# Two edits to a hybrid mixer kernel on eight cores: the output gate's silu split over ScalarE and VectorE, and one convolution-matrix load moved in SyncE's queue

## Chip, cores and metric

The kernel runs on one Trainium2 chip, on all 8 of its cores at once; no core talks to another. The time is device microseconds (us) from start to end on the slowest core. An engine here is TensorE (PE), VectorE (DVE), ScalarE (ACT), GpSimd (POOL) or SyncE (SP), which only issues DMAs.

## What is computed

Two layers of a backbone: norm, four token mixers fed by one input projection, gates that merge them, an output projection, and a SwiGLU feed-forward part. Each core holds 2048 tokens of 1024 channels. What matters here is mixer B, a gated linear recurrence in chunks, and mixer A, a convolution of width 31:

```python
o = o_fw + flip(o_bw)                                   # mixer B
o = o * lax.rsqrt(jnp.mean(o * o, axis=-1, keepdims=True) + EPS)
o = o.reshape(B, L, W_B).astype(q.dtype) * norm_g * jax.nn.silu(g_out)
u = a_val * jax.nn.sigmoid(a_gate)                      # mixer A
u = along_grid(lambda t: depthwise_conv(t, p["conv_a_w"]), u, rows, vertical=False)
```

The gate is silu(g) = g * sigmoid(g). Mixer B also has a forget gate, a sigmoid followed by a logarithm, a cumulative sum (the scan) and two exponentials.

## The kernel before, in words

The mixer stage of a layer is a software pipeline of steps s = -2 to 17, written out by hand in each engine's program (`pe_step` L1055, `act_step` L1309, `dve_step` L1655, `pool_step` L2051). An engine works strictly in the order of its program and waits on semaphores. There are 16 jobs J: two halves of the heads, two directions of the scan, four quarters of 512 tokens. In step s the jobs are in five states (`stages`, L1050): f = s+2 (forget gate projected, sigmoid L1344, logarithm L1351), a = s+1 (exponentials L1320 and L1326, keys), b = s (transposed keys L1334, states L1481, scores), c = s-1 (output) and d = s-2 (output normalised and gated). Only the jobs with J % 8 >= 4 are the second direction of their tokens (`second`); 8 of 16 jobs, so 16 in both layers. For them alone the output gate is projected, in step J+1 as c (`pe_G`), its silu is taken by ScalarE at the end of that step (L1379), and in step J+2, as d, the sum of squares (`pe_OS`), its Ln and Exp (L1359, L1361) and VectorE's products L1722 and L1727 follow. L1727 reads the silu `sgl`.

PE's order in a step: F of job f, the transpose of job b, filler 0, KV of b, output of c, scores of b, OS of d, Q of a, filler 1, G of c, filler 2. The fillers carry mixer A's convolution (blocks v = 0 to 7 at filler slots 13, 15, 16, 18, 19, 21, 22, 24, where slot n = 3s+i-3, so blocks 0 to 7 stand in steps 5 to 9), its statistics (`AS`), and from step 9 on mixer C. DVE's order: the two products of job a (L1665, L1673), states of b, the sum of c, k of f, filler 0, PT of b, qp and qt of a (L1708, L1712), scan of f (L1717), products of d, fillers 1 and 2. In layer 0 VectorE and GpSimd also build the convolution matrices (L1514) in the fillers; layer 1 loads them ready-made.

Projections share PSUM banks 0, 1 and at times 2. `pe_bank` takes the one used longest ago and waits for the event that frees what it held; for a G bank that is the signal `osilu`. While the convolution runs (slots 13 to 24) bank 2 is its own, and only 0 and 1 rotate. Worked through, the bank of G is next taken by: OS in step 6; F, the first matmul of the step, in steps 7, 8 and 9; Q in step 14; OS in steps 15 and 16; in both layers.

ScalarE's functions lie in tables; a load of a table stands in the trace as ACT_TABLE_LOAD under the line of the instruction that needs it.

SyncE's program (L2214) issues, in this order around the change: after state 5 the stores and loads of mixer A's first half; after state 7 `sp_wg_in(0)` and `sp_a_in(0)` (L2160); then at states 9, 11, 13, 15 the matrices v = 2; 3; 4, 5; 6, 7. `sp_a_in(0)` stores the second half of the input to HBM, loads matrix v = 1, and issues eight loads `pu<-ub` (L2177) that block 4 and later need. `sp_wg_in` (L2189) does nothing in layer 0. In layer 1 it waits until its buffer is free: for v = 2 until convolution block 0 has been computed (`wg_free`, L1518). Convolution block v waits for its matrix.

Of the kernel before, what the change touches and what calls it, by code (L numbers as in the profile page):

```python
# [7 lines left out]
AF = mybir.ActivationFunctionType  # L8
ALU = mybir.AluOpType
# [11 lines left out]
           d=2560, merge=2816)  # L21
# [36 lines left out]
def apx(base, free):  # L58
    return bass.AP(base.tensor, base.offset, [list(base.ap[0])] + [list(f) for f in free])
# [108 lines left out]
def make_cat(inp):  # L168
# [3 lines left out]
    for c in range(8):  # L172
        for a in range(16):
# [24 lines left out]
A_BUILD = {9: (0, 1), 10: (2, 3), 12: (4, 5), 13: (6, 7), 14: (8, 9), 15: (10, 11), 16: (12, 13), 17: (14, 15, 16, 17), 18: (18, 19), 19: (20, 21),  # L198
           20: (22, 23, 24, 25), 21: (26, 27), 22: (28, 29), 23: (30, 31)}
A_LN, A_TN, A_SILU = 26, 29, 43  # L200
WG_AT = {9: (2,), 11: (3,), 13: (4, 5), 15: (6, 7)}
MODS = list(zip(range(4, 12), ((1, 0), (3, 0), (6, 1), (10, 0), (11, 2), (13, 0), (14, 2), (16, 0))))
C_IN = {25: (0, 0), 26: (0, 1), 29: (0, 2), 32: (0, 3), 35: (1, 0), 37: (1, 1), 40: (1, 2), 43: (1, 3)}
C_CONV = {28: (0, 0), 31: (0, 1), 33: (0, 2), 34: (0, 3), 38: (1, 0), 41: (1, 1), 44: (1, 2), 46: (1, 3)}
# [6 lines left out]
SIGNALS = ("cs", "lb0", "lb1", "lb2", "lb3", "modmm", "mod", "am", "af",  # L211
           "sq_act", "sq_pool", "sq_dve", "stat", "ln", "rstd", "nt", "h_act", "h_pool",
           "pf", "sig", "k", "lnf", "scan", "e1", "em", "pq", "qp", "qt", "kp32", "kp", "kh", "kn", "tr", "khT", "zv", "vtm",
           "decay", "e1t", "kv", "st", "sb", "zero", "ones", "score", "pt", "out", "oacc", "oadd",
           "osq", "osum", "oln", "orec", "pg", "osilu", "of", "ob",
           "zag", "asig", "zav", "au", "auhi", "aulo", "apad", "halo", "tabh", "tabl", "wgp", "wgd", "cmm", "aev",
           "accb", "sq2", "acq", "asum", "amean", "avar0", "avar", "aln", "ars", "at0", "at1", "ua",
           "cw", "cpad", "zcc", "ccp", "zcx", "cu", "c1", "zcb", "uc",
# [5 lines left out]
def second(J):  # L224
    return J % 8 >= 4
# [17 lines left out]
def mod_place(l, s, i):  # L243
    return [(l, b) for b, at in MODS if at == (s, i)]
# [1064 lines left out]
def act_step(K, l, s):  # L1309
    act, S = K.act, K.S  # L1310
    f, a, b, c, d = stages(s)
    if s < 2:
        x_free(K, act, l, s + 2)
    if a is not None:
        act.wait_ge(S["scan"], (l, a))
        if a >= 2:
            act.wait_ge(S["kh"], (l, a - 2))
            act.wait_ge(S["qp"], (l, a - 2))
            act.wait_ge(S["e1t"], (l, a - 2))
        act.e.activation(out=K.e1[a % 2][:], in_=K.sg_t[a % 2][:], func=AF.Exp).then_inc(*S["e1"].up((l, a)))  # L1320
        act.wait_ge(S["scan"], (l, a))
        if a >= 2:
            act.wait_ge(S["kh"], (l, a - 2))
            act.wait_ge(S["kp"], (l, a - 2))
            act.wait_ge(S["kn"], (l, a - 2))
        act.e.activation(out=K.em_t[a % 2][:], in_=K.sg_t[a % 2][:], func=AF.Exp, scale=-1.0).then_inc(*S["em"].up((l, a)))  # L1326
    if l == 0 and s < 1:
        act_squares(K, (0, "m"), s + 3)
    if b is not None:
        act.wait_ge(S["tr"], (l, b))  # L1330
        if b >= 2:
            act.wait_ge(S["kv"], (l, b - 2))
        o = 512 * (b % 2)
        act.e.activation(out=K.khT[b % 2][:].rearrange("p a b -> p (a b)"), in_=K.pst[:, o:o + 512], func=AF.Copy).then_inc(*S["khT"].up((l, b)))  # L1334
    if d is not None and second(d):
        act.wait_ge(S["oadd"], (l, d))
        if d != 4:
            act.wait_ge(S["osum"], (l, d - 1 if d != 12 else 7))
        act.e.activation(out=K.sqb[:], in_=K.o_acc[:, GS[JOBS[d][2]]], func=AF.Square).then_inc(*S["osq"].up((l, d)))
    if f is not None:  # L1340
        act.wait_ge(S["pf"], (l, f))
        if f >= 2:
            act.wait_ge(S["em"], (l, f - 2))
        act.e.activation(out=K.sg_t[f % 2][:], in_=K.ps[K.bank[("F", l, f)]][:], func=AF.Sigmoid).then_inc(*S["sig"].up((l, f)))  # L1344
    act_fill(K, l, s, 0)
    if f is not None:
        p, dr, g = JOBS[f]
        act.wait_ge(S["sig"], (l, f))
        if f:
            act.wait_ge(S["scan"], (l, f - 1))  # L1350
        act.e.activation(out=K.lf_t[:], in_=K.sg_t[f % 2][:], func=AF.Ln, scale=K.omlt[:, l, dr * 2 + p:dr * 2 + p + 1],  # L1351
                         bias=K.lbt[:, l, dr * 2 + p:dr * 2 + p + 1]).then_inc(*S["lnf"].up((l, f)))
    if l == 0 and s < 1:
        act_rstd(K, (0, "m"), s + 3)
    if d is not None and second(d):
        act.wait_ge(S["osum"], (l, d))
        if d != 4:
            act.wait_ge(S["ob"], (l, d - 1 if d != 12 else 7))
        act.e.activation(out=K.r_t[:], in_=K.ps[K.bank[("OS", l, d)]][:], func=AF.Ln, bias=mp(K, "epsD"), scale=1.0 / 64).then_inc(*S["oln"].up((l, d)))  # L1359
        act.wait_ge(S["oln"], (l, d))  # L1360
        act.e.activation(out=K.r_t[:], in_=K.r_t[:], func=AF.Exp, scale=-0.5).then_inc(*S["orec"].up((l, d)))  # L1361
    if c is not None and not second(c):
        act.wait_ge(S["out"], (l, c))
        if c >= 8:
            act.wait_ge(S["of"], (l, [i for i in range(4, 8) if JOBS[i][2] == JOBS[c][2]][0]))
        act.e.activation(out=K.o_acc[:, GS[JOBS[c][2]]], in_=K.ps[6][:], func=AF.Copy).then_inc(*S["oacc"].up((l, c)))
    if a is not None:
        act.wait_ge(S["kp32"], (l, a))
        act.wait_ge(S["zero"], l)
        if a >= 2:  # L1370
            act.wait_ge(S["score"], (l, a - 2, 1))
            act.wait_ge(S["score"], (l, a - 2, 0))
        act.e.activation(out=key_blocks(K.keys[a % 2], JOBS[a][1], -1), in_=source_blocks(K.em_t[a % 2], 0, 0), func=AF.Copy).then_inc(*S["kp"].up((l, a)))
    act_fill(K, l, s, 1)
    if c is not None and second(c):
        act.wait_ge(S["pg"], (l, c))
        if c not in (4, 5):
            act.wait_ge(S["ob"], (l, {12: 6, 13: 7}.get(c, c - 2)))
        act.e.activation(out=K.sgl[c % 2][:], in_=K.ps[K.bank[("G", l, c)]][:], func=AF.Silu).then_inc(*S["osilu"].up((l, c)))  # L1379
    if f is not None and f < 4:  # L1380
        for i in (2 * f, 2 * f + 1):
            act.wait_ge(S["zv"], (l, i))
            act.e.activation(out=K.v_tm[:, 2 * i:2 * i + 2, :].rearrange("p a b -> p (a b)"), in_=K.ps[K.bank[("V", l, i)]][:], func=AF.Copy).then_inc(
                *S["vtm"].up((l, i)))
    if l == 0 and s < 1:
        act_affines(K, (0, "m"), s + 3)
    act_fill(K, l, s, 2)
# [267 lines left out]
def dve_step(K, l, s):  # L1655
    dve, S = K.dve, K.S
# [3 lines left out]
    if a is not None:  # L1660
        dr = JOBS[a][1]
        endc = 31 if dr == 0 else 0
        dve.wait_ge(S["em"], (l, a))
        dve.wait_ge(S["k"], (l, a))
        dve.e.tensor_tensor(out=K.em_t[a % 2][:], in0=K.em_t[a % 2][:], in1=K.k_t[a % 2][:], op=ALU.mult).then_inc(*S["kp32"].up((l, a)))  # L1665
        dve.wait_ge(S["kp32"], (l, a))
        dve.wait_ge(S["e1"], (l, a))
        dve.wait_ge(S["zero"], l)
        if a >= 2:
            dve.wait_ge(S["tr"], (l, a - 2))  # L1670
            dve.wait_ge(S["score"], (l, a - 2, 0))
            dve.wait_ge(S["score"], (l, a - 2, 1))
        dve.e.tensor_tensor(out=key_blocks(K.keys[a % 2], dr, 0), in0=source_blocks(K.em_t[a % 2], dr, 0),  # L1673
                            in1=apx(K.e1[a % 2][:, endc:endc + 1], [[128, 4], [32, 4], [0, 32]]), op=ALU.mult).then_inc(*S["kh"].up((l, a)))
    for mb in mod_place(l, s, 0):
        dve_mod(K, *mb, K.bank[("mod",) + mb])
    if l == 0 and s < 1:
# [274 lines left out]
def pool_tables(K, l, J):  # L1952
# [15 lines left out]
    gp.wait_ge(S["decay"], (l, J, 3))  # L1968
    c0 = 3 if dr else 0
    gp.e.tensor_tensor(out=K.dec[J % 2][:], in0=apx(t[:, 4, c0:c0 + 1], [[4, 4]]), in1=mp(K, "keepB" if dr else "keepF"), op=ALU.mult).then_inc(*S["decay"].up((l, J, 4)))  # L1970
    gp.wait_ge(S["ones"], l)
    if J:
        gp.wait_ge(S["qt"], (l, J - 1))
    first = apx(t[:, 3, 3:4], [[4, 4], [-16, 4], [0, 32]]) if dr else apx(t[:, 0, 0:1], [[4, 4], [16, 4], [0, 32]])
# [70 lines left out]
def pool_ones(K, l):  # L2045
    gp, S = K.gp, K.S
    for t in K.T:
        gp.e.memset(t[:, 0, :], 1.0).then_inc(*S["ones"].up(l))


def pool_step(K, l, s):  # L2051
# [108 lines left out]
def sp_a_in(K, l, ch):  # L2160

    sp, S = K.sp, K.S
    sp.wait_ge(S["halo"], (l, 3 if ch else 7))
    for hl in range(2):
        dst = bass.AP(K.ub_d.tensor, K.ub_d[ch, 0:1, 0:1].offset + hl * 24576, [[49152, 16], [3072, 8], [1, 3072]])
        sp.e.dma_start(out=dst, in_=K.stg[:, ch, hl].rearrange("p a b -> p (a b)")).then_inc(*S[f"ust{ch}"].up((l, hl)))
    diag_free(K, sp, l)
    if l == 0:
        sp.wait_ge(S["tabl"], (l, 0))
    sp.wait_ge(S["aulo"], (l, 3 if ch else 7))  # L2170
    sp.wait_ge(S[f"ust{ch}"], (l, 1))
    if ch == 0:
        sp_wg_in(K, l, 1)
    for c in range(8):
        src = bass.AP(K.ub_d.tensor, K.ub_d[ch, 0:1, 0:1].offset + c * 3072, [[192, 16], [24576, 32], [1, 192]])
        dst = apx(K.pu[16 * c:16 * c + 16, 1 - ch, 0, 0, 0:1], [[192, 32], [1, 192]])
        sp.e.dma_start(out=dst, in_=src).then_inc(*S[f"uld{ch}"].up((l, c)))  # L2177
# [157 lines left out]
```

## Time and profile before

| | us |
|---|---|
| three runs | 2360.88, 2454.07, 2503.51 |
| their median | 2454.07 |
| the profiled execution | 2357.88 |
| its span on the slowest core (core 7) | 2356.7 |
| PE, DVE, ACT, POOL busy on it | 2117.4, 1147.4, 788.3, 894.6 |
| mixer steps of layer 0 / layer 1 | to about 389 / about 1219 to 1518 |

The span runs from the first to the last instruction; 1.2 us lie around it. Busy time is the sum over an engine's instructions.

### The profile page before, as it was taken

Reading aid. Unit: us, or ns where it says so; the run is one execution under the profiler, and the core shown is the slowest. Engines: PE = TensorE matmul, PEld = TensorE weight load, DVE = VectorE, ACT = ScalarE, POOL = GpSimd, SP = SyncE. Lnnn points to the kernel's source line nnn. Section 1 sums busy time; section 2 is a strip of 40 time slices with the busy share of each in tenths; the row PEclk is TensorE's granted clock in tenths of the full one; section 3 lists DMA queues with packets and bytes.
Section 4 is the critical chain, followed back from the end, with each engine's and each line's share of the span. In section 5 each row is a group of like instructions: output and inputs, shape, how many; then the busy total and the mean of one; then the engine's idle time right before and its main releaser. Section 6 shows DMA issues by size and latency. Waiting matters only on the chain.

```text
span 2356.7 us, 35915 instructions; the slowest of 8 cores (2344.4 to 2356.7 us)
## 1 busy us (share of the span) xinstructions
PE 2117.4 (90%) x12400; PEld 1005.1 (43%) x12400; DVE 1147.4 (49%) x1562; ACT 788.3 (33%) x1141; POOL 894.6 (38%) x929
## 2 busy tenths in 40 slices
PE   2587868999998999999988787799999999999997
PEld 1245433444443444444444453344444444444443
DVE  1668786793336212221366568678433721222226
ACT  2676735222224110011147683632222521001111
POOL 3558551794434230210146445259544400000011
PEclk8898989999999999999999898899999999999999
DMA  9364444224141453232263943612314022212213
GB/s 217 82 103 79 76 97 91 45 37 107 23 104 33 78 116 65 49 64 43 65 157 62 174 112 61 145 28 54 92 34 104 14 45 41 45 28 41 47 25 143
DMA packets 69664, 178.39 MB, mean 76 GB/s; under 512 B 31472, under 2 KB 44528, under 8 KB 60272
## 3 DMA queue, kind: packets, MB, share of 16 engines
q0 software_dynamic: 18544, 95.82, 24.4%
q1 hardware_dynamic: 50944, 80.28, 12.7%
q8 instruction: 103, 1.69, 0.3%
q14 instruction: 73, 0.60, 0.1%
HBM read 236.25 MB, written 35.65 MB: 115 GB/s over the span
## 4 chain that ended last, share of the span: by engine, by line
PE 75%; DVE 9%; issue 5%; ACT 5%; DMA 4%; SPq 1%; POOL 0%; DVEq 0%; ACTq 0%; POOLq 0%
PE ps L791 50%; PE ps L1187 13%; PE ps L1145 4%; PE ps L1127 3%; DMA wp<-wt 3%; DVE ntmp L770 1%; PE ps L688 1%; DVE sg_t L1717 1%; PE ps L883 1%; PE ps L1003 1%; DVE PT L1700 1%; SPq L2177 1%; DVE ring L1481 1%; ACT h L709 1%; PE ps L1118 1%
## 5 line engine op out<-in xcount | busy, mean ns | idle before, releaser
L791 PE MATMUL ps<-h,wp 128*128 128x512 bf16 x6272 | 1456.0, 387 | 93.2 <-POOL h L711 18.8
L791 PEld LDWEIGHTS ps<-h,wp 128*128 128x128 bf16 x6272 | 616.4, 99 | 858.1 <-issue 167.6
L1935 DVE TENSOR_TENSOR act<-ps,sil 128x512 bf16<-128x512 f32 x176 | 121.4, 691 | 483.6 <-PE ps L791 474.0
L607 POOL DMA_DIRECT2D wp<-wt x120 | 68.5, 571 | 688.8 <-PE ps L791 510.9
L1441 ACT ACTIVATE sil<-ps 128x512 f32<-128x512 f32 x176 | 104.6, 597 | 643.5 <-PE ps L791 643.4
L1187 PE MATMUL ps<-act,wp 128*128 128x512 bf16 x1408 | 305.5, 379 | 4.1 <-DVE act L1935 4.1
L1429 ACT ACTIVATE sg<-ps 128x512 f32<-128x512 f32 x256 | 152.9, 597 | 383.2 <-PE ps L791 365.1
L1875 DVE SCALAR_TENSOR_TENSOR x<-ps,mod,x 128x512 f32<-128x512 f32 x192 | 144.2, 751 | 241.5 <-PE ps L1187 194.1
L1187 PEld LDWEIGHTS ps<-act,wp 128*128 128x128 bf16 x1408 | 137.5, 98 | 171.1 <-issue 5.9
L1855 POOL TENSOR_TENSOR mt<-mt,pr 128x512 f32<-128x512 f32 x96 | 145.5, 1515 | 125.8 <-DVE pr L1830 124.0
L670 POOL TENSOR_TENSOR sq<-x 128x512 bf16<-128x512 f32 x80 | 92.8, 1177 | 158.7 <-DVE x L1875 90.7
L1830 DVE TENSOR_TENSOR pr<-ps,sg 128x512 f32<-128x512 f32 x128 | 87.8, 687 | 115.1 <-ACT sg L1429 58.7
L1145 PE MATMUL ps<-merged,wp 128*128 128x512 bf16 x512 | 111.8, 379 | 3.1 <-DVE pr L1832 3.1
L770 DVE TENSOR_TENSOR ntmp<-x,rstd 128x512 f32<-128x512 f32 x128 | 93.3, 763 | 15.5 <-ACT h L709 7.8
L1855 POOL TENSOR_TENSOR merged<-mt,pr 128x512 bf16<-128x512 f32 x48 | 86.3, 1797 | 36.0 <-DVE pr L1832 34.0
L1855 POOL TENSOR_TENSOR macc<-macc,pr 128x512 f32<-128x512 f32 x32 | 65.4, 2048 | 59.3 <-DVE pr L1830 57.8
L1832 DVE SCALAR_TENSOR_TENSOR pr<-ps,cpk_sb,sg 128x512 f32<-128x512 f32 x64 | 47.8, 747 | 67.4 <-POOL mt L1855 55.6
L1145 PEld LDWEIGHTS ps<-merged,wp 128*128 128x128 bf16 x512 | 50.0, 98 | 63.9 <-issue 4.0
L1990 POOL TENSOR_TENSOR keys<-em,T 128x384 bf16<-128x384 f32 (+2 forms) x96 | 63.2, 684 | 11.6 <-DVE em L1665 11.6
L668 ACT ACTIVATE sq<-x 128x512 bf16<-128x512 f32 x60 | 34.9, 619 | 96.4 <-DVE x L1875 88.9
L839 PE MATMUL ps<-cs_bf,wp 128*128 128x1 bf16 x768 | 23.0, 164 | 48.6 <-DMA wp<-wt 39.2
L1481 DVE SCALAR_TENSOR_TENSOR ring<-ring,dec,ps 128x64 f32<-128x64 f32 x128 | 35.7, 279 | 51.9 <-PE ps L924 41.8
(149 smaller groups left out, 2140.1 us busy)
## 6 DMA issues: line engine op xcount, KB each, us to landing
wp<-wt POOLq DMA_DIRECT2D x52, 1024.0 KB, 10.0
wp<-wt POOLq DMA_DIRECT2D x48, 512.0 KB, 6.2
x<-xT SPq DMA_DIRECT2D x8, 2048.0 KB, 16.4
wp<-wt POOLq DMA_DIRECT2D x16, 704.0 KB, 6.9
xs<-x SPq DMA_DIRECT2D x4, 2048.0 KB, 7.7
x<-xs SPq DMA_DIRECT2D x4, 2048.0 KB, 13.7
yT<-yb SPq DMA_DIRECT2D x32, 256.0 KB, 2.5
ub<-stg SPq DMA_DIRECT2D x8, 768.0 KB, 6.6
```

Of the source, the lines that this page charges most:

```text
L670: eng.e.tensor_tensor(out=K.sq[kc][:], in0=xin, in1=xin, op=ALU.mult).then_inc(*S["sq_" + how].up((tag, g, kc)))
L770: dve.e.tensor_tensor(out=K.tmp[i % NTMP][:], in0=K.x[:, g, kc, :], in1=K.rstd[g % 2][:], op=ALU.mult).then_inc(*S["nt"].up((tag, g, kc)))
L791: i = K.pe.e.matmul(K.ps[bank][:], lhsT=wt[:, off + kc * step:off + kc * step + 128], rhs=K.h[:, kc, GS[g]], start=(kc == 0), stop=(kc == ...
L1127: i = pe.e.matmul(K.ps[yb][:], lhsT=w, rhs=outs[j][:, c, GS[g]], start=(c == 0), stop=(c == 1))
L1145: i = pe.e.matmul(K.ps[u % 4][:], lhsT=wt[:, o:o + 128], rhs=K.merged[:, m, GS[g]], start=(m == 0), stop=(m == KC - 1))
L1187: i = pe.e.matmul(K.ps[u % 4][:], lhsT=wt[:, o:o + 128], rhs=K.ffa[:, jj, GS[g]], start=(jj == 0), stop=(jj == 10))
L1429: act.e.activation(out=K.sg[n % 2][:], in_=K.ps[2 * (n % 3) + 1][:], func=AF.Sigmoid).then_inc(*S["sg"].up((l, m, g, j)))
L1441: act.e.activation(out=K.sil[u % 2][:], in_=K.ps[2 * (u % 2)][:], func=AF.Silu).then_inc(*S["fsil"].up((l, hf, jj, g)))
L1830: dve.e.tensor_tensor(out=dst, in0=yb[:], in1=K.sg[n % 2][:], op=ALU.mult).then_inc(*S["prod"].up(key))
L1855: gp.e.tensor_tensor(out=acc_out, in0=acc, in1=pr, op=ALU.add).then_inc(*S["gadd"].up((l, m, g, j)))
L1875: dve.e.scalar_tensor_tensor(out=K.x[:, g, n, :], in0=K.ps[u % 4][:], scalar=K.mod[:, l, c0 + n:c0 + n + 1], in1=K.x[:, g, n, :], op0=ALU. ...
L1935: dve.e.tensor_tensor(out=K.ffa[:, jj, GS[g]], in0=K.ps[2 * (u % 2) + 1][:], in1=K.sil[u % 2][:], op=ALU.mult).then_inc(*S["fact"].up((l, ...
```

## The change

The silu of the output gate becomes a sigmoid on ScalarE, one step later, right behind the two exponentials, and a product with the projection on VectorE, behind the second product of job a; `osilu` is now raised by that product. `sp_wg_in(2)` moves from state 9 to in front of the eight `pu<-ub` loads. To have a semaphore for `gsig`, two signals of memsets are merged.

```diff
-WG_AT = {9: (2,), 11: (3,), 13: (4, 5), 15: (6, 7)}
+WG_AT = {11: (3,), 13: (4, 5), 15: (6, 7)}
...
 # act_step, behind em
+    if d is not None and second(d):
+        act.wait_ge(S["pg"], (l, d))
+        if d not in (4, 5):
+            act.wait_ge(S["ob"], (l, {12: 6, 13: 7}.get(d, d - 2)))
+        act.e.activation(out=K.sgl[d % 2][:], in_=K.ps[K.bank[("G", l, d)]][:], func=AF.Sigmoid).then_inc(*S["gsig"].up((l, d)))
...
 # act_step, behind act_fill(K, l, s, 1)
-    if c is not None and second(c):
-        act.wait_ge(S["pg"], (l, c))
-        if c not in (4, 5):
-            act.wait_ge(S["ob"], (l, {12: 6, 13: 7}.get(c, c - 2)))
-        act.e.activation(out=K.sgl[c % 2][:], in_=K.ps[K.bank[("G", l, c)]][:], func=AF.Silu).then_inc(*S["osilu"].up((l, c)))
...
 # dve_step, behind kh
+    if d is not None and second(d):
+        dve.wait_ge(S["gsig"], (l, d))
+        dve.e.tensor_tensor(out=K.sgl[d % 2][:], in0=K.ps[K.bank[("G", l, d)]][:], in1=K.sgl[d % 2][:], op=ALU.mult).then_inc(*S["osilu"].up((l, d)))
...
 # pool_tables
-    gp.wait_ge(S["ones"], l)
+    gp.wait_ge(S["zero"], l)
...
 # sp_a_in, in front of the loop over pu
     if ch == 0:
         sp_wg_in(K, l, 1)
+        sp_wg_in(K, l, 2)
```

## Rows read from the trace of the kernel before

**Rows 1.** The page's chain that ended last, by engine
```profile
PE 75%; DVE 9%; issue 5%; ACT 5%; DMA 4%; SPq 1%; POOL 0%; DVEq 0%; ACTq 0%; POOLq 0%
```
**Rows 2.** ScalarE's table loads by line: busy us, mean ns | idle before, releaser
```profile
L1344 ACT ACT_TABLE_LOAD x32 | 41.1, 1283 | 5.8 <-PE ps L791 5.2
...
L1320 ACT ACT_TABLE_LOAD x16 | 20.5, 1283 | 0.8 <-DVE sg_t L1717 0.5
...
L1379 ACT ACT_TABLE_LOAD x14 | 18.0, 1283 | 44.4 <-PE ps L791 44.4
```
**Rows 3.** VectorE's group of the same form as the new product
```profile
L1489 DVE TENSOR_TENSOR ug<-ps,ug 128x512 f32<-128x512 f32 x16 | 10.9, 679 | 0.9 <-PE ps L791 0.8
```
**Rows 4.** Timeline of ScalarE, layer 1, start of step 8: start us, us, what
```profile
1371.23 1.28 ACT L1379 ACT_TABLE_LOAD   x1 [2.44 <-PE ps L791]
...
1373.14 1.28 ACT L1320 ACT_TABLE_LOAD   x1
```
**Rows 5.** Timeline of VectorE and PE around the start of the same step
```profile
1368.58 1.21 DVE L1717 TENSOR_TENSOR_SCAN sg_t<-mpk_sb,lf_t 128x512 f32<-128x512 f32 x1
...
1375.69 0.69 DVE L1665 TENSOR_TENSOR em<-em,k_t 128x512 f32<-128x512 f32 x1 [2.37 <-ACT em L1326]
1376.62 0.71 DVE L1673 TENSOR_TENSOR keys<-em,e 128x512 bf16<-128x512 f32 x1 [0.24 <-DVE em L1665]
1378.32 1.43 DVE L1481 SCALAR_TENSOR_TENSOR ring<-ring,dec,ps 128x64 f32<-128x64 f32 x4 [0.98 <-PE ps L924]
...
1373.27 1.89 PE L791 MATMUL ps<-h,wp 128*128 128x512 bf16 x8 [0.55 <-ACT sgl L1379]
```
**Rows 6.** Timeline of layer 0, steps 7, 8, 9: VectorE, and F of step 8
```profile
224.09 0.69 DVE L1665 TENSOR_TENSOR em<-em,k_t 128x512 f32<-128x512 f32 x1 [2.60 <-ACT em L1326]
...
226.44 1.43 DVE L1481 SCALAR_TENSOR_TENSOR ring<-ring,dec,ps 128x64 f32<-128x64 f32 x4 [0.71 <-PE ps L924]
...
240.41 3.25 PE L791 MATMUL ps<-h,wp 128*128 128x512 bf16 x8
...
242.43 0.71 DVE L1665 TENSOR_TENSOR em<-em,k_t 128x512 f32<-128x512 f32 x1
...
247.14 1.43 DVE L1481 SCALAR_TENSOR_TENSOR ring<-ring,dec,ps 128x64 f32<-128x64 f32 x4 [3.05 <-PE ps L924]
...
261.42 0.69 DVE L1665 TENSOR_TENSOR em<-em,k_t 128x512 f32<-128x512 f32 x1 [0.93 <-ACT em L1326]
...
264.25 1.43 DVE L1481 SCALAR_TENSOR_TENSOR ring<-ring,dec,ps 128x64 f32<-128x64 f32 x4 [1.19 <-PE ps L924]
```
**Rows 7.** Timeline of SyncE's queue, layer 1
```profile
1324.08 15.31 SPq L2177 DMA_DIRECT2D pu<-ub  x8
...
1342.94 0.38 SPq L2197 DMA_DIRECT2D wgb<-wg  x1
...
1344.35 0.38 SPq L2197 DMA_DIRECT2D wgb<-wg  x1
```
**Rows 8.** Timeline of PE on core 7: convolution blocks 0, 1, 2 of layer 1
```profile
1326.88 2.33 PE L1003 MATMUL ps<-pu,wgb 128*128 128x128 bf16 x36
...
1335.27 3.10 PE L1003 MATMUL ps<-pu,wgb 128*128 128x128 bf16 x36 [2.38 <-DMA wgb<-wg]
...
1349.64 4.00 PE L1003 MATMUL ps<-pu,wgb 128*128 128x128 bf16 x36 [4.36 <-DMA wgb<-wg]
```
**Rows 9.** The same on core 1, blocks 0 and 2, and that core's span
```profile
1330.36 2.33 PE L1003 MATMUL ps<-pu,wgb 128*128 128x128 bf16 x36
...
1349.47 4.00 PE L1003 MATMUL ps<-pu,wgb 128*128 128x128 bf16 x36 [1.75 <-DMA wgb<-wg]
...
core 1: 2355.8 us, clock 0.961
```
**Rows 10.** Timeline of ScalarE and PE at the end of layer 1's mixer steps
```profile
1512.68 1.28 ACT L1379 ACT_TABLE_LOAD   x1
...
1517.98 4.33 PE L791 MATMUL ps<-h,wp 128*128 128x512 bf16 x13 [2.26 <-ACT r_t L1359]
```

More of the change, by code:

```diff
@@ L213 @@
            "pf", "sig", "k", "lnf", "scan", "e1", "em", "pq", "qp", "qt", "kp32", "kp", "kh", "kn", "tr", "khT", "zv", "vtm",
-           "decay", "e1t", "kv", "st", "sb", "zero", "ones", "score", "pt", "out", "oacc", "oadd",
-           "osq", "osum", "oln", "orec", "pg", "osilu", "of", "ob",
+           "decay", "e1t", "kv", "st", "sb", "zero", "score", "pt", "out", "oacc", "oadd",
+           "osq", "osum", "oln", "orec", "pg", "gsig", "osilu", "of", "ob",
            "zag", "asig", "zav", "au", "auhi", "aulo", "apad", "halo", "tabh", "tabl", "wgp", "wgd", "cmm", "aev",
@@ L2047, in pool_ones @@
     for t in K.T:
-        gp.e.memset(t[:, 0, :], 1.0).then_inc(*S["ones"].up(l))
+        gp.e.memset(t[:, 0, :], 1.0).then_inc(*S["zero"].up(l))
 def pool_step(K, l, s):
```

## The prediction

> **What bounds the kernel now.** I read the page's chain first. PE holds 75% of it [rows 1], but that is a mean: the chain is pure PE in the gates and the feed-forward part, which the change doesn't touch. The change lies in the mixer steps, where the chain passes from engine to engine, so the other views are taken there, step by step: ScalarE's groups for the number of table loads, the timelines of each engine for who is late, and SyncE's timeline for the load.
>
> The groups show that the line of the silu has 14 table loads and 44.4 us of waiting for PE in front of them; the exponential of the next step has 16 loads and hardly a wait in front [rows 2]. So ScalarE comes late to the exponential: it stood waiting for the projection of G. The timeline of one step shows it. In layer 1 the scan of step 7 ends at 1368.58 + 1.21 = 1369.79, and the exponential could run then; but the queue waits for G until 1371.23, loads a table, takes the silu, loads the next table at 1373.14 and gets to the exponential at 1374.42 [rows 4, 5]. VectorE is idle 2.37 us for its result [rows 5]. That is what the first edit takes out of the way.
>
> The third thing to see is what PE waits for in the same place. F, its first matmul of the step, waits 0.55 us for the silu [rows 5], because F takes the bank that G held. From F's start to VectorE's first state update it is 1378.32 - 1373.27 = 5.05 us: F, the transpose, a convolution block and KV all lie between, in PE's order. VectorE waits 0.98 us for them already.
>
> **The first edit on ScalarE.** Counted through the steps of a layer by which table is loaded when: the seven silu loads go, and five of the loads at L1320 (steps 6 to 9 and 14) go. In steps 6 to 9 the new sigmoid's load replaces the one at L1344. In steps 14 to 17 there are four new loads for the sigmoid, one more at L1359 in step 14, and one more for mixer A's silu in step 16, less the one at L1379 there which is among the seven. That is 6 fewer a layer, 12 in all, at 1.283 us each [rows 2]: 15.4 us less work on ScalarE. The sigmoid itself costs what the silu cost (of the 1.91 us from load to load, the load has 1.28 and the silu 0.63 [rows 4]). On VectorE 16 products of 0.68 us come in [rows 3], 10.9 us.
>
> Little of the 15.4 us is on the path, because of where the bank is given back. `osilu` was raised by ScalarE as soon as the silu was done. Now it is raised by VectorE in the next step, behind the fillers of the step before, and behind the two products of job a. Behind the new wait for `gsig` on VectorE stand the states, and behind these everything else; PE's F waits for that product in steps 7, 8 and 9, and behind F stand the transpose, the convolution block and KV, for which VectorE waits next. So the two engines now take turns. In such a step VectorE runs the new product (0.68 us) and then idles for the whole stretch from F to the states, 5.05 us; with 0.1 us for the hand-over that is 5.8 us between the second product of a and the states. Against that stand the wait there before, and the wait for the exponential that goes.
>
> In layer 0, where VectorE also builds matrices and is busy from step to step, all of it counts [rows 6]. Step 7: 5.8 - 0.71 - 2.60 = 2.5. Step 8: 5.8 - 3.05 - 0 = 2.7; before this step F ran at half speed after a pause (3.25 us for its eight matmuls, and 247.14 - 240.41 = 6.73 us to the states), and if it does so again 1.7 more. Step 9: 5.8 - 1.19 - 0.93 = 3.7. Sum 8.9 to 10.6; I take 9.5. Below that it ends at 3, if VectorE's builds run faster when GpSimd is less often beside them.
>
> In layer 1 VectorE has no builds. Step 8 gives 5.8 - 0.98 - 2.37 = 2.45 [rows 5], three such steps 7.3. ScalarE's chain was also a bound here and gets shorter, so some is had back; the low end is 3, I take 5.5. In steps 6, 14 and 15 the bank goes to OS or Q, which come late in PE's order, so the product hides in VectorE's wait for KV; the step ends no later. There 0 is taken, from -2 to +1 each; the exponential is earlier but VectorE's fillers aren't.
>
> **The tail of the steps.** In steps 15 and 16 ScalarE takes eight silus of mixer A. The gate's silu lay among them in step 15 without a load. Now a sigmoid comes between, in step 16: one load and 0.6 us for it, one load to get silu back, less 0.5 for the silu that was there, 2.7 us on ScalarE. The load that the last silu needed at 1512.68 turns into the load of the last sigmoid. PE's first matmul of the gates waits for ScalarE there, at 1517.98 [rows 10]. Some 0.5 us are gained in step 14. I take +2.2 a layer, 4.4; ends 0 and 5.4.
>
> **The second edit.** In layer 0 it does nothing. In layer 1 the load of v = 2 was issued at 1342.94, behind the 15.31 us in which SyncE's queue issued the eight `pu` loads [rows 7], and block 2 waited 4.36 us for it on core 7; block 1 waited 2.38 us for its own, which shared the DMA engines with them [rows 8]. Moved ahead, it waits for block 0, done at 1326.88 + 2.3 = 1329.2, and is issued then. The `pu` loads are held back by 5.1 us, from 1324.08; block 1's load then runs alone for so long. Block 2 can follow block 0 after 1349.64 - 1326.88 - 4.36 - 2.38 = 16.0 us in place of 22.8, and runs at full clock: 2.33 us, not 4.00, when PE has not paused before it. That is 6.7 + 1.6 = 8.3 us on core 7. But the time is that of the slowest core, and on core 1, 0.9 us shorter, block 2 waited only 1.75 us [rows 9]: 1.75 + 1.6 = 3.4 us. What is late next is the load of v = 3: at 1344.35 it stood behind the `pu` loads, and stands behind them still, so it leaves SyncE at about 1344 to 1349; block 3 is due at about 1352. I count nothing for that; it may cost up to 4 us. `pu` itself is due for block 4, a step later; it has some 10 us to spare. The stores of the states wait meanwhile; nothing reads them soon.
>
> A rule on loads bears on that. By the Trainium skill, "DMA: Bandwidth & Descriptors", section "Queues, rings and completion order", descriptors of one queue are consumed in ring order on each DMA engine. By that rule v = 3 also lands behind the `pu` data, which speaks for the upper of the two ends.
>
> **The sum**, against the profiled execution. Both cores get 9.5 + 5.5 + 4.4 = 19.4 us. Core 7: 2356.7 + 19.4 - 8.3 = 2367.8. Core 1: 2355.8 + 19.4 - 3.4 = 2371.8. The slower of them, with the 1.2 us around the span (2357.88 - 2356.7), is 2373.0 us, 0.6% over 2357.88. The median of the three runs is 2454.07, 4.1% above the profiled execution; the three lie 142.6 us apart for one program, ten times what I argue about. My sum holds for an execution like the profiled one.
>
> **The rivals.**
> - *The tables pay* (faster). If ScalarE sets the pace in all these steps and the bank costs nothing, the loads come off the path, 15.4 us, and the second edit gives 8.3: 2357.88 - 23.7 = 2334. For it: the 44.4 us of waiting ahead of the silu and VectorE's 2.37 us wait. Against it: F's wait for the bank. If the wait for G counted too, it would be 60 us and 2298. By the Trainium skill, "ScalarE: Activation LUTs", section "Table sets: the hidden batching unit", activations are to be batched by table set, which is what the edit does. Its section "What ACT_TABLE_LOAD costs" gives 2.66 us for a switch, a drain included, by which twelve would be worth 32 us. The trace doesn't agree on the price: 1.91 us from one load to the next hold a load and a silu and leave no room for a drain [rows 4].
> - *The bank costs little* (a small gain). If the step is bound by the convolution's own hand-overs and not by F, the growth in steps 7 to 9 is absorbed by the waits there: 2357.88 - 3.4 to 8.3, with the tail +4.4 or not: 2352. For it: VectorE waits in every one of these steps.
> - *Two queues in series* (slower). The bank hand-over costs its full 10.6 and 7.3 us, the tail 5.4, and the move of the load gives nothing back, as block 3 now waits behind `pu` for what block 2 waited before, and 4 us more. It decides from the point where v = 3 lands after 1356. 2357.88 + 23.3 + 4 = 2385, slower, still within 2%.
> - *The load isn't earlier*: if block 0 ended after the `pu` loads had been issued (1339.4), the move would do nothing or hold `pu` up. It ends at 1329.2, so this has next to no chance.
>
> **How the numbers follow.** Chances: the forecast 0.45, the small gain 0.22, two queues in series 0.18, the tables pay 0.12, other 0.03. The forecast's own range, from the ends of its terms on an execution like the profiled one, is 2352 to 2388. The low end of the whole reaches towards the tables' rival, 2342. The high end has to take in that runs of one program lie so far apart: the median of the runs of before with the forecast's shift is 2454.07 + 15.1 = 2469, so 2470. A measurement of this kernel tells about 2% from no change, 47 us; no case but the 2298 reaches that. Faster by over 2%: 0.06; within 2%: 0.87; slower by over 2%: 0.07, mostly for a wait I haven't seen.
>
> **What would show it right or wrong.** Table loads: 12 fewer, none at the exponential behind a silu. In steps 7, 8, 9 of both layers PE's F waits for VectorE's new product, and VectorE's wait before the state update is near 5 us. If these waits stay near 1 us, the main term is wrong. On SyncE the load of v = 2 is issued near 1329 and block 2 doesn't wait; if block 3 waits for its matrix instead, the second edit was sized too well. Between steps 15 and 17 ScalarE has a load of silu more. A time below 2350 or above 2390 in an execution like the profiled one would say that a term is missing.

## The result and the profile after

The kernel after the change takes 2490.32 us in the median of its executions and the kernel before 2360.27. They spread from 2386.54 to 2733.46 and from 2358.71 to 2503.51 us. In some executions of either program cores of one die end late at a lower granted clock, so the ratio is taken from the executions least touched by that, and for three experiments the median core of these is given beside it. The ratio, from two such executions of the changed kernel, is 1.0117, interval 1.0100 to 1.0133. That is 24 to 31 us slower on 2359. The profiled execution took 2388.36 us against 2357.88, its span 2387.1 us on core 4; the eight cores lie between 2377.4 and 2387.1. The forecast for such an execution was 2373.0, with a range of its own from 2352 to 2388.

The page's chain by engine hardly moved, as in [rows 1]; a mean over the whole span doesn't show 30 us:

```profile
PE 74%; DVE 10%; issue 6%; ACT 5%; DMA 2%; DVEq 0%; POOL 0%; another core or an unknown queue 0%; ACTq 0%; POOLq 0%
```

The groups show it. Two of them, TensorE's 512-column matmuls and VectorE's state update (busy us, mean ns of one | idle just before, and its releasers; core 4, the slowest of the changed kernel):

```profile
L791 PE MATMUL ps<-h,wp 128*128 128x512 bf16 x6117 | 1442.9, 387 | 132.9 <-DVE sgl L1677 30.3 <-DVE qt L1715 17.7 <-POOL h L711 12.6
...
L1481 DVE SCALAR_TENSOR_TENSOR ring<-ring,dec,ps 128x64 f32<-128x64 f32 x128 | 35.7, 279 | 82.5 <-PE ps L924 72.1 <-DVE ring L1481 0.7
```

Matmuls of L791 now wait 30.3 us for `sgl` of L1677, the new product; before, nothing of the kind was among that group's three largest releasers. The state update waits 72.1 us for KV (L924), 41.8 before. The two engines have begun to take turns.

ScalarE's loads of tables, which answer to [rows 2]:

```profile
L1349 ACT ACT_TABLE_LOAD x24 | 30.8, 1283 | 4.2 <-PE ps L791 3.8
...
L1331 ACT ACT_TABLE_LOAD x16 | 20.5, 1283 | 12.7 <-PE ps L791 12.6
...
L1320 ACT ACT_TABLE_LOAD x6 | 7.7, 1283 | 0.1
```

L1320 has 6 loads in place of 16; on ScalarE as a whole there are 1129 instructions in place of 1141, the twelve loads fewer, and 772.9 us busy in place of 788.3. The saving is there to the last load, 15.4 us, and the kernel is slower.

Step 7 of layer 1 on core 7, with the same sequence as step 8 in [rows 4] and [rows 5] (timeline; start, duration, what, and in brackets the idle time and its releaser):

```profile
1366.89 0.61 ACT L1326 ACTIVATE em<-sg_t 128x512 f32<-128x512 f32 x1
1368.58 1.89 PE L791 MATMUL ps<-h,wp 128*128 128x512 bf16 x8
1370.55 1.28 ACT L1331 ACT_TABLE_LOAD   x1 [3.04 <-PE ps L791]
1371.42 0.68 DVE L1665 TENSOR_TENSOR em<-em,k_t 128x512 f32<-128x512 f32 x1
1371.84 0.60 ACT L1331 ACTIVATE sgl<-ps 128x512 f32<-128x512 f32 x1
1372.95 0.69 DVE L1677 TENSOR_TENSOR sgl<-ps,sgl 128x512 f32<-128x512 f32 x1
1373.79 2.42 PE L791 MATMUL ps<-h,wp 128*128 128x512 bf16 x8 [2.88 <-DVE sgl L1677]
1375.99 0.63 PE L898 MATMUL pst<-cbf_sb,keys 128*128 128x128 bf16 x4
1376.42 3.21 PE L1003 MATMUL ps<-pu,wgb 128*128 128x128 bf16 x36
1379.56 0.32 PE L924 MATMUL ps<-v_tm,khT 128*64 128x64 bf16 x8
1380.13 1.44 DVE L1481 SCALAR_TENSOR_TENSOR ring<-ring,dec,ps 128x64 f32<-128x64 f32 x4 [6.49 <-PE ps L924]
```

The exponential (L1326) no longer stands behind G: it is done by 1367.5, and VectorE doesn't wait for it. So far the edit works. But F, the group at 1373.79, waits 2.88 us for the product, and VectorE then waits 6.49 us for what stands behind F. Look also at durations: the convolution block takes 3.21 us and not 2.33, as block 0 does in [rows 8]. F and the state update of step 8, the step of [rows 5]:

```profile
1393.23 3.57 PE L791 MATMUL ps<-h,wp 128*128 128x512 bf16 x8 [3.64 <-DVE sgl L1677]
...
1400.94 1.43 DVE L1481 SCALAR_TENSOR_TENSOR ring<-ring,dec,ps 128x64 f32<-128x64 f32 x4 [7.86 <-PE ps L924]
```

VectorE waits 7.86 us there, where it had waited 2.37 + 0.98 us before, and F takes 3.57 us and not 1.89.

Layer 0 is plainer, step 8 on core 7, which answers to [rows 6]:

```profile
250.52 0.68 DVE L1677 TENSOR_TENSOR sgl<-ps,sgl 128x512 f32<-128x512 f32 x1
...
251.35 3.57 PE L791 MATMUL ps<-h,wp 128*128 128x512 bf16 x8 [4.91 <-DVE sgl L1677]
...
258.39 1.44 DVE L1481 SCALAR_TENSOR_TENSOR ring<-ring,dec,ps 128x64 f32<-128x64 f32 x4 [7.19 <-PE ps L924]
```

F waits 4.91 us and then needs 3.57 us for its eight matmuls; 7.04 us pass from its start to the state update, where the working had 5.05. The stretches of time of that core say why (busy us of each engine in the stretch, the granted clock, DMA share, GB/s):

```profile
245.90:251.30 5.40, 0.54 (x4) 0.23 (x4) 5.06 (x7) 0.13 (x1) 4.22 (x6) 0.75 0.88 146
251.40:255.00 3.60, 3.60 (x11) 1.37 (x12) 0.00 (x0) 0.00 (x0) 0.83 (x2) 0.50 0.33 68
```

In the first stretch TensorE is busy for 0.54 of 5.40 us; in the second, F's, the granted clock is 0.50, the lower of its two levels (1.2 GHz, not 2.4). The Trainium skill, "TensorE: Matmul & The Clock Gate", section "What's actually happening", has the clock at the lower level when TensorE has stood idle and at the upper when it has been busy; by that the trace agrees, with 3.57 / 8 = 0.446 us for a matmul of F here and 1.89 / 8 = 0.236 us in [rows 5].

The steps, read as the time from the start of one step's state update (`ring`) to the next step's, and from step 15's to the start of the gates (first `ud<-ps` on ScalarE), core 7 of each profile, us. "6 to 9" has three numbers, for the intervals that end in steps 7, 8 and 9:

| | before | after | load move alone | split alone |
|---|---|---|---|---|
| layer 0, 6 to 9 | 20.2 20.7 17.1 | 26.8 25.2 23.4 | 21.7 20.7 17.1 | 22.6 26.3 23.9 |
| layer 1, 6 to 9 | 23.3 16.0 15.7 | 23.6 20.8 18.5 | 19.1 16.1 15.7 | 23.8 20.3 19.8 |
| 15 to gates, layers 0, 1 | 28.1 27.6 | 31.4 31.2 | 28.1 27.0 | 31.5 31.2 |
| 5 to gates, layers 0, 1 | 201.4 197.5 | 224.0 206.7 | 203.2 192.4 | 220.3 211.4 |

The last two columns are the first two experiments. In the last row, which starts just ahead of what the change touches, after is 22.6 and 9.2 us longer on this core.

### The profile page after: what moved, and what is told of

The parts are those of the page before. It is cut to its first block, busy times and chain, and to the rows that moved or that the text cites. A ratio compares the mean times of both kernels' runs of the same rounds, so it can differ in the third digit from the quotient of the medians.

```text
span 2387.1 us, 35719 instructions; the slowest of 8 cores (2377.4 to 2387.1 us)
## 1 busy us (share of the span) xinstructions
PE 2106.5 (88%) x12186; PEld 1006.5 (42%) x12400; DVE 1165.7 (49%) x1578; ACT 772.9 (32%) x1129; POOL 902.9 (38%) x929
## 3 DMA queue, kind: packets, MB, share of 16 engines
q0 software_dynamic: 18544, 95.82, 23.3%
## 4 chain that ended last, share of the span: by engine, by line
PE 74%; DVE 10%; issue 6%; ACT 5%; DMA 2%; DVEq 0%; POOL 0%; another core or an unknown queue 0%; ACTq 0%; POOLq 0%
PE ps L791 49%; PE ps L1187 13%; PE ps L1145 4%; PE ps L1127 3%; DMA wp<-wt 2%; DVE ntmp L770 1%; PE ps L1003 1%; DVE sg_t L1720 1%; PE ps L688 1%; PE ps L883 1%; DVE PT L1703 1%; DVE ring L1481 1%; DVE em L1665 1%; ACT h L709 1%; PE ps L1118 1%
## 5 line engine op out<-in xcount | busy, mean ns | idle before, releaser
L791 PE MATMUL ps<-h,wp 128*128 128x512 bf16 x6117 | 1442.9, 387 | 132.9 <-DVE sgl L1677 30.3
L791 PEld LDWEIGHTS ps<-h,wp 128*128 128x128 bf16 x6272 | 616.3, 99 | 883.1 <-issue 195.4
L770 DVE TENSOR_TENSOR ntmp<-x,rstd 128x512 f32<-128x512 f32 x128 | 93.0, 761 | 15.4 <-ACT h L709 7.3
L1145 PEld LDWEIGHTS ps<-merged,wp 128*128 128x128 bf16 x512 | 50.0, 98 | 63.9 <-issue 4.0
L1481 DVE SCALAR_TENSOR_TENSOR ring<-ring,dec,ps 128x64 f32<-128x64 f32 x128 | 35.7, 279 | 82.5 <-PE ps L924 72.1
```

Source lines behind the costliest of these rows:

```text
L770: dve.e.tensor_tensor(out=K.tmp[i % NTMP][:], in0=K.x[:, g, kc, :], in1=K.rstd[g % 2][:], op=ALU.mult).then_inc(*S["nt"].up((tag, g, kc)))
L791: i = K.pe.e.matmul(K.ps[bank][:], lhsT=wt[:, off + kc * step:off + kc * step + 128], rhs=K.h[:, kc, GS[g]], start=(kc == 0), stop=(kc == ...
L1145: i = pe.e.matmul(K.ps[u % 4][:], lhsT=wt[:, o:o + 128], rhs=K.merged[:, m, GS[g]], start=(m == 0), stop=(m == KC - 1))
```

## The experiments

Each ratio is to the kernel before, run on the same chip in the same call, with its 95% interval. Where two experiments are compared with each other, or with the changed kernel, this is the difference of two such ratios.

**Each edit alone.** The first kernel has only `sp_wg_in(K, l, 2)` ahead of the `pu` loads:

```diff
-WG_AT = {9: (2,), 11: (3,), 13: (4, 5), 15: (6, 7)}
+WG_AT = {11: (3,), 13: (4, 5), 15: (6, 7)}
...
         sp_wg_in(K, l, 1)
+        sp_wg_in(K, l, 2)
```

> The kernel before with the second edit alone (the load of v = 2 ahead of the pu loads). My theory: it is no part of the slowdown. Block 2 of layer 1 no longer waits for its matrix (4.36 us before on core 7), and layer 1 gets 0 to 4 us shorter on the slowest core, ratio 0.998 to 1.000; layer 0 is unchanged. Rival (the held-back pu loads and state stores cost): ratio 1.002 or more, and a new wait for a DMA in front of block 3 or 4.

Measured: 0.9982 (0.9972 to 0.9991), 4.2 us less. SyncE's queue and the convolution blocks on core 7, which answer to [rows 7] and [rows 8]:

```profile
1323.63 5.32 SPq L2198 DMA_DIRECT2D wgb<-wg  x2
1329.00 11.38 SPq L2178 DMA_DIRECT2D pu<-ub  x8
1344.39 0.38 SPq L2198 DMA_DIRECT2D wgb<-wg  x1
```

```profile
1326.21 2.33 PE L1003 MATMUL ps<-pu,wgb 128*128 128x128 bf16 x36
...
1333.02 2.33 PE L1003 MATMUL ps<-pu,wgb 128*128 128x128 bf16 x36 [0.79 <-DMA wgb<-wg]
...
1343.38 3.45 PE L1003 MATMUL ps<-pu,wgb 128*128 128x128 bf16 x36
...
1352.62 2.33 PE L1003 MATMUL ps<-pu,wgb 128*128 128x128 bf16 x36
```

The second load of the first row is v = 2, issued by 1329.0; block 2 follows block 0 after 17.2 us in place of 22.8 and waits for no load. Block 3 (1352.62) doesn't wait either, on this core or any other, so the 4 us that it might have cost are not there; whether its load landed behind the `pu` data these rows don't tell, only that it was there in time. But block 2 still runs at a low clock (3.45 us; 0.62 granted from 1343.4 to 1346.8), after a wait of TensorE for ScalarE of 1.96 us shortly before it. This edit is a small gain.

The second kernel has only the split of the silu, the rest of the diff:

> The kernel before with the first edit alone (the silu split). My theory: all of the slowdown is here, ratio 1.012 to 1.014 (about +30 us), with layer 0 some 22 us longer and layer 1 8 to 14 us. Rival (a part comes from the load move): ratio below 1.008.

Measured: 1.0141 (1.0128 to 1.0155), 33.3 us more. The whole slowdown is the split; the load move softens it, by 0.0024 as the difference of the two ratios.

**The place of the product on VectorE.** Here the new product stands ahead of the two products of job a, nothing else changed:

```diff
 # dve_step
+    if d is not None and second(d):
+        dve.wait_ge(S["gsig"], (l, d))
+        dve.e.tensor_tensor(out=K.sgl[d % 2][:], in0=K.ps[K.bank[("G", l, d)]][:], in1=K.sgl[d % 2][:], op=ALU.mult).then_inc(*S["osilu"].up((l, d)))
     if a is not None:
         dve.wait_ge(S["em"], (l, a))
...
-    if d is not None and second(d):
-        dve.wait_ge(S["gsig"], (l, d))
-        dve.e.tensor_tensor(...)
```

> The changed kernel with the new VectorE product ahead of the two products of job a, not behind them. The bank comes back 1.6 us earlier in every step, at the same VectorE work. Theory of the bank: F starts about 1.6 us earlier in steps 7, 8, 9 of both layers, about 10 us less in all than the changed kernel, ratio near 1.008. Rival (the product costs as work on VectorE): no change against the changed kernel, ratio 1.012.

Measured: 1.0090 (1.0076 to 1.0104), 0.0027 or 6 us below the changed kernel, where 10 us had been expected; the two intervals overlap by a hair (1.0100 to 1.0104). The trace shows the same direction: 5 to gates is 216.5 and 198.6 us in place of 224.0 and 206.7. VectorE does the same work; only the bank comes free sooner. So the cost depends on when the bank is given back, and not only on the 10.9 us of products. In step 8 of layer 0 F waits 3.48 us where it waited 4.91, and the clock stays low:

```profile
244.99 3.57 PE L791 MATMUL ps<-h,wp 128*128 128x512 bf16 x8 [3.48 <-DVE sgl L1662]
```

**TensorE's clock.** Twelve matmuls of 512 columns into a bank that is free then, ahead of F in steps 7, 8 and 9. Their result is thrown away, and most of their time was idle before:

```diff
 # pe_step, ahead of F
+    if s in (7, 8, 9):
+        pe_bank_wait(K, 2)
+        for i in range(12):
+            K.pe.e.matmul(K.ps[2][:], lhsT=K.ident, rhs=K.h[:, i % KC, GS[0]], start=True, stop=True)
```

> The changed kernel with 12 extra matmuls of 128x512 on PE ahead of F in steps 7, 8, 9, into bank 2, whose content no one needs then; they fill some 2.6 us of the time in which PE waits for the product. If the lower clock after the pause is the part of the cost that I left out, F takes 1.9 us again and not 3.57, block by block the convolution 2.3 and not 3.2, and the kernel is 10 to 15 us shorter than the changed one, ratio 1.006 to 1.008. If the clock doesn't matter to the path: no change or a little longer, ratio 1.012 to 1.014.

Measured: 1.0075 (1.0061 to 1.0088), 0.0042 or 10 us below the changed kernel. Step 8 of layer 0:

```profile
242.84 4.44 PE L1061 MATMUL ps<-h,cbf_sb 128*128 128x512 bf16 x12
247.85 1.89 PE L791 MATMUL ps<-h,wp 128*128 128x512 bf16 x8 [0.57 <-DVE sgl L1681]
249.79 2.33 PE L1003 MATMUL ps<-pu,wgb 128*128 128x128 bf16 x36
...
252.90 1.43 DVE L1485 SCALAR_TENSOR_TENSOR ring<-ring,dec,ps 128x64 f32<-128x64 f32 x4 [5.20 <-PE ps L924]
```

(The third and fourth rows are of the same step, the last one of VectorE.) F takes 1.89 us and the block 2.33, and from F to the state update it is 252.90 - 247.85 = 5.05 us, just what the prediction had taken from a step at full clock. In five of the six steps it is so, from 4.8 to 5.1 us; in step 7 of layer 0 F still takes 3.29 us. In the split alone it is 252.86 - 245.09 = 7.77 us in that step:

```profile
245.09 3.57 PE L791 MATMUL ps<-h,wp 128*128 128x512 bf16 x8 [5.01 <-DVE sgl L1677]
248.88 3.21 PE L1003 MATMUL ps<-pu,wgb 128*128 128x128 bf16 x36
...
252.86 1.43 DVE L1481 SCALAR_TENSOR_TENSOR ring<-ring,dec,ps 128x64 f32<-128x64 f32 x4 [7.92 <-PE ps L924]
```

**The bank freed at once.** For jobs 4 to 7 ScalarE copies G out of its bank where the silu stood (a copy needs no table of its own: there is no load ahead of it), takes the sigmoid of the copy behind F's sigmoid, and VectorE multiplies the two from SBUF at the place of the changed kernel. Jobs 12 to 15 have the silu as before.

```diff
 # act_step, where the silu was
+        act.e.activation(out=K.sgl[c % 2][:], in_=K.ps[...][:], func=AF.Copy if c < 8 else AF.Silu).then_inc(*S["osilu"].up((l, c)))
 # behind F's sigmoid
+        act.e.activation(out=K.r_t[:], in_=K.sgl[d % 2][:], func=AF.Sigmoid).then_inc(*S["gsig"].up((l, d)))
 # dve_step, behind kh
+        dve.e.tensor_tensor(out=K.sgl[d % 2][:], in0=K.sgl[d % 2][:], in1=K.r_t[:], op=ALU.mult)
```

> The changed kernel, but for the four jobs in steps 6 to 9 of a layer ScalarE copies G out of its bank where the silu stood (a Copy, no table) and that copy gives the bank back; the sigmoid follows next to the forget gate's, from the copy, and VectorE's product stands where it stood, now with both operands in SBUF. Jobs 12 to 15 use the silu as before. Theory of the bank: the waits of F for the product go, steps 7 to 9 are as short as before or up to 1.5 us shorter each, ratio 0.993 to 0.999. Rival (the product or the wait for the sigmoid costs on VectorE): the product and its wait are still there, so steps 7 to 9 stay long, ratio 1.005 or more.

Measured: 1.0046 (1.0013 to 1.0080) on the slowest core, and 1.0000 on the median core (2355.2 us, and 2355.25 for the kernel before; the changed kernel has 2383.6). 5 to gates is 204.3 and 193.8 us in place of 224.0 and 206.7, together 0.8 us less than before the change. Of the 32.6 us that this is below the changed kernel, 26.9 lie in steps 7 to 9, where the copy is, and 7.3 in the tail, which has its silu back; the other steps are a little longer. F waits 0.40 us at most in steps 7 to 9 and runs at full clock. So with the bank freed at the old place, and the tail as it was, the slowdown is gone; the gain over the kernel before that was expected didn't come. The timeline of VectorE, step 8 of layer 0, shows another wait in the same place:

```profile
247.18 0.69 DVE L1684 TENSOR_TENSOR sgl<-sgl,r_t 128x512 f32<-128x512 f32 x1 [2.23 <-ACT r_t L1349]
247.79 1.43 DVE L1488 SCALAR_TENSOR_TENSOR ring<-ring,dec,ps 128x64 f32<-128x64 f32 x4
```

The product waits for the second sigmoid, and the states stand behind it; from F (at 241.27) to the states it is 6.52 us. In the next kernel the product is moved behind the states and the sum of job c, nothing else:

> As e5_copy_frees_bank, but VectorE's product of the copy and the sigmoid stands behind the state update and the sum of job c, not ahead of them. In the profile of e5 VectorE waits 2.23 us for the second sigmoid in step 8 of layer 0 before it can update the states, and the product itself has 0.69. Theory (what was left of the cost in e5 is that wait and that product ahead of the states, three or four steps a layer): 5 to 10 us below e5, ratio to the kernel before 0.993 to 0.999, the wait of 2.23 us gone and the states waiting for PE instead. Rival (what was left is the additional sigmoid and copy on ScalarE, 1.2 us in each step of the second direction): the time stays at e5's, ratio 1.000 to 1.005.

Measured: 0.9992 (0.9976 to 1.0008), no difference from the kernel before. The 5 to 10 us against the last kernel that were expected are not there: the median core has 0.9993, and 5 to gates is 204.1 and 193.0 us, 1.0 us less in all. By the slowest core the step looks larger, from 1.0046, but that interval is a wide one. The wait for the sigmoid is gone, and what the state update waits for is KV again, as before the change (step 8 of layer 0):

```profile
248.61 1.43 DVE L1488 SCALAR_TENSOR_TENSOR ring<-ring,dec,ps 128x64 f32<-128x64 f32 x4 [0.69 <-PE ps L924]
```

So that wait was hardly on the path. Both kernels have 107 table loads on ScalarE, sixteen fewer than before, and the load move, which alone gave 0.9982.

**The tail.** The changed kernel with the silu on ScalarE, at its old place, for jobs 12 to 15 alone:

```diff
-    if d is not None and second(d):
+    if d is not None and second(d) and d < 8:
...
+    if c is not None and second(c) and c >= 8:
+        act.e.activation(out=K.sgl[c % 2][:], in_=K.ps[...][:], func=AF.Silu).then_inc(*S["gsig"].up((l, c)))
```

> The changed kernel with jobs 12 to 15 of each layer back on the silu; jobs 4 to 7 stay split. Theory: the tail's 3 to 4 us a layer go (loads of a table between mixer A's silus), about 7 us less than the changed kernel, ratio near 1.009, and the time from state 13 to the gates is again 56 to 57 us and not 60. Rival (the tail is hidden): no change against the changed kernel.

Measured: 1.0137 (1.0093 to 1.0180) on the slowest core, an interval too wide to tell it from the changed kernel. The median core has 1.0091, near the 1.009 that was expected: 2376.7 us, and 2383.6 in the changed kernel. Its profile has 15 to gates at 28.1 and 27.5 us, as before the change (after: 31.4 and 31.2), and a span of 2380.9 us against 2387.1. By the trace the tail is 3.4 + 3.6 = 7 us, and by the median core 6.9.

**All three remedies** on the changed kernel: the product first, the twelve matmuls, the tail's silu.

> The changed kernel with the edits of e3, e4 and e6 together: the new product ahead of the two products of job a, twelve idle matmuls ahead of F in steps 7, 8 and 9 (their result is thrown away), and silu on ScalarE as before in jobs 12 to 15. If the three costs (VectorE's order, TensorE's clock after the pause, the tail) are separate, their gains add up: 1.0117 less 0.0027, 0.0042 and 0.0029 gives 1.002. If the clock and the order share a cost (the same stretch from F to the states), 1.003 to 1.006. If one of the three gives nothing where another is in place: above 1.006. The waits of F for VectorE's product stay in the profile in all three cases, shorter by some 1.5 us.

Measured: 1.0012 (0.9998 to 1.0026). The sum of the three gains, the tail's taken from the trace, was to give 1.002, and a cost shared by the first two 1.003 to 1.006; so they are separate costs, and with them all but 3 us of the slowdown is gone. Against the load move alone, 0.9982, some 7 us are still lost, 4.3 and 2.3 us of them in steps 7 to 9 of the two layers. F's waits for VectorE were expected to stay, but only one is left in these six steps, 0.72 us in step 8 of layer 0. In others the twelve matmuls themselves hold F back, as in step 8 of layer 1, where the product ends at 1369.04 and F starts 1.07 us later:

```profile
1367.52 2.75 PE L1063 MATMUL ps<-h,cbf_sb 128*128 128x512 bf16 x12
...
1368.35 0.69 DVE L1673 TENSOR_TENSOR sgl<-ps,sgl 128x512 f32<-128x512 f32 x1 [0.24 <-ACT sgl L1337]
...
1370.11 1.89 PE L791 MATMUL ps<-h,wp 128*128 128x512 bf16 x8
```

## Why the prediction missed

The direction held, and so did the mechanism in the main, a bank given back late; the size of the first edit's cost did not: 19.4 us were forecast for it and 33.3 measured, and for both edits 15.1 forecast and 24 to 31 measured. The profiled execution, 2388.36, lies at the end of the forecast's own range, 2388. That the median, 2490.32, lies above 2470 says little of the change: that end was put from three executions that lie 142.6 us apart, and the six after the change lie 346.9 us apart. By the steps of the prediction:

- *ScalarE's loads*: twelve fewer, 15.4 us less work, and no gain in the time from it. "The tables pay" (2334) is out, by the split alone at 1.0141. The load's price held too: 1.28 us with the next activation right behind it (1370.55 and 1371.84), and no drain ahead of it: in the tail's rows below a load starts at 1533.90, and the activation before it ends at 1533.88.
- *F waits for VectorE's product in steps 7 to 9*: shown in the trace, and by the copy that frees the bank, which takes the long waits away. "The bank costs little" (2352) is out.
- **The step that failed** is the stretch from F to the states, "5.05 us", from which "5.8 us between the second product of a and the states" came. It was read from a step in which TensorE had waited 0.55 us and ran at full clock [rows 5]. The change itself makes TensorE stand for 2.9 to 4.9 us ahead of F. In the changed kernel F then takes 2.4 to 3.6 us in all six steps, as it runs at the lower level wholly or in part, the transpose and part of the block are slow with it, and the stretch is 6.3 to 7.7 us. In the split alone it is so in four of the six, with 7.2 to 7.8 us; in step 7 of either layer F ran at full clock behind waits of 3.39 and 2.88 us, and the stretch was 4.8 us:

```profile
221.78 1.89 PE L791 MATMUL ps<-h,wp 128*128 128x512 bf16 x8 [3.39 <-DVE sgl L1677]
```

  These steps tell the two cases apart. In layer 0 step 7 grew by 2.4 us, where 2.5 had been worked out; steps 8 and 9 grew by 5.6 and 6.8, where 2.7 and 3.7 had been. I had seen the lower clock in layer 0, "1.7 more", but put it into the upper end of one step. It is the 6.73 - 5.05 us of a step in which the block ran in 2.49 us and F in 3.25; in the split alone they take 3.21 and 3.57 there, which makes it 7.77. In layer 1 I left it out. In the split alone, steps 7 to 9 grew by 14.8 and 8.8 us (from 58.0 to 72.8 and from 55.1 to 63.9) where 9.5 and 5.5 were taken; the upper ends, 10.6 and 7.3, were too low as well. That is 8.6 of the 13.9 us that were missing, and the six stretches together are 9.5 us longer than six times 5.05. The twelve matmuls, put into the changed kernel, give 10 us back.
- *The tail*: 2.2 us a layer forecast, upper end 2.7; 3.4 and 3.6 in the split alone. The cause looked for was right, as ScalarE's timeline in the changed kernel shows for step 16 and what TensorE waits for in the end:

```profile
1531.47 1.28 ACT L1331 ACT_TABLE_LOAD   x1
...
1533.26 0.62 ACT L1344 ACTIVATE sqb<-o_acc 128x512 bf16<-128x512 f32 x1
1533.90 1.28 ACT L1277 ACT_TABLE_LOAD   x1
...
1543.02 0.58 PE L871 MATMUL ps<-sqb,cbf_sb 128*128 128x512 bf16 x1 [4.12 <-ACT sqb L1344]
1545.87 6.48 PE L791 MATMUL ps<-h,wp 128*128 128x512 bf16 x22 [2.26 <-ACT r_t L1364]
```

  The 2.7 us of new work are these two loads and the sigmoid, less the silu that was there. But OS (L871) of the last job stands behind ScalarE for 4.12 us in place of 1.65. The 0.5 us of step 14 aren't gained: all steps between 5 and 15 but 6 to 9 are together 0.8 and 1.5 us longer. The 4.4 us taken for the tail were 7.0.
- *The load move*: net -4.3 us was the forecast on the slowest core (2371.8 against 2356.7 + 19.4), -4.2 measured alone. That the net fits is in part luck, as its parts were not as worked out: the wait for the load went, but of "runs at full clock" only 0.55 of 1.6 us came. In the changed kernel block 2 doesn't wait for its load either, but steps 6 to 7 of layer 1 are no shorter than in the split alone (23.6 against 23.8 us); there TensorE stands 3.57 us in the matmuls ahead of it, for nothing that the profile shows:

```profile
1363.35 0.97 PE L839 MATMUL ps<-cs_bf,wp 128*128 128x1 bf16 x31 [3.57 <-issue]
...
1365.01 3.73 PE L1003 MATMUL ps<-pu,wgb 128*128 128x128 bf16 x36
```

  What holds it there wasn't tried and stays open.
- *"Two queues in series"* (2385) had the right time and half the reason: the bank's upper ends were nearer to the truth, but its deciding condition, block 3 waiting for v = 3, didn't occur.

The sum with the measured terms: 14.8 + 8.8 for steps 7 to 9, 7.0 for the tail, 2.3 for the steps between is 32.9 us, against 33.3 by the ratio of the split alone. These are core 7's. In the mean of the eight cores steps 7 to 9 grew by 14.8 and 12.0 us, since core 7 had the longest steps of layer 1 before, with its waits for matrices.

## What to carry to other kernels

An operation that reads PSUM also gives back a bank: before it is moved to another engine or a later step for the sake of fewer table loads, find who takes that bank next, and what that engine's queue still has ahead of the release. A wait that a change puts ahead of TensorE is to be priced with the matmuls behind it at the lower clock too, not only as the trace of before shows them. If the operation has to move, copy the projection out first, where it always was read; here that took the slowdown out of steps 7 to 9, and where the product then stood mattered little. But even that only came out even, so the sixteen loads it saves bought nothing.

## What the hardware showed beside that

- Work that is thrown away can pay: 12 x 6 idle matmuls in TensorE's waits made the changed kernel 10 us faster.
- The product of job a on VectorE, 0.69 us in [rows 5] and [rows 6], took 1.45 us in step 8 of layer 1, where it now runs beside GpSimd's product of the same size. GpSimd started first, and VectorE's time is its own plus 0.76 us, where GpSimd had 0.90 us left:

```profile
1389.93 1.07 POOL L1978 TENSOR_TENSOR e1t<-e,T 128x512 f32<-128x512 f32 x1
1390.10 1.45 DVE L1665 TENSOR_TENSOR em<-em,k_t 128x512 f32<-128x512 f32 x1
```

  That the two share something is read from these rows only; no run takes it apart.
